# Four conditioning pieces in two slots of FS, outside the FFN's weight ring

### What is the reference?

```python
def adaln(cond, w, b):                      # (n, D) -> (n, 6, D): shift, scale, gate for mixer and FFN
    m = jax.nn.silu(cond) @ w + b
    return m.reshape(cond.shape[0], N_MOD, D_MODEL)

def swiglu(h, w_gate, w_up, w_down):
    return (jax.nn.silu(h @ w_gate) * (h @ w_up)) @ w_down

for i in range(DEPTH):                      # D_MODEL 1024, D_FF 2816
    mp, ms = adaln(c_ctx[None, :], mod_w[i], mod_b[i]), adaln(c, mod_w[i], mod_b[i])
    ...                                     # layer 0: op, os_ = rglru_mixer(...), layer 1: chunk_mlp_mixer(...)
    xp = xp + mp[:, 2] * op
    xs = xs + ms[:, 2] * os_
    hp = rmsnorm(xp, norm_ffn[i]) * (1.0 + mp[:, 4]) + mp[:, 3]
    hs = rmsnorm(xs, norm_ffn[i]) * (1.0 + ms[:, 4]) + ms[:, 3]
    xp = xp + mp[:, 5] * swiglu(hp, ffn_w_gate[i], ffn_w_up[i], ffn_w_down[i])
    xs = xs + ms[:, 5] * swiglu(hs, ffn_w_gate[i], ffn_w_up[i], ffn_w_down[i])
```

### What was edited?

The four pieces of the FFN gate's conditioning leave the ring. They are loaded by a stream of their own (B) on the POOL queue, two at a time, into the second half of FS, and tile 1's first four op pieces, which use the same place, wait until the PE has read all four. The PLAN texts of PE, ACT, DVE and POOL are new between tile 0's op and tile 1's op; in all the PE has 184 instead of 193 matmuls nobody reads there.

```diff
 def ffn_pieces():
-    out, c = [], CBASE[3]
+    out, c = [], CBASE[4]
...
-        mods = {0: 4, 2: 8, 4: 8, 5: 8}.get(s, 0)
+        mods = {2: 8, 4: 8, 5: 8}.get(s, 0)
...
+FRING.lay([("c", k) for k in range(20, 24)], ["fa", "fb"])
 FPIECES = ffn_pieces()
...
 PLAN pe, from tile 0's op on:
-F6 P F2 M Z2 M Z4 M Z3 M Z5 F Z6 M2 Z13 P Z8 M Z3 F Z3 M Z3 F Z3 P M2 P F5 P F2 P F2 P M2 F M2 Z9 M Z3 M Z2 F2 D F M2 Z4 F M2 Z2 F2 D F Z6 F M2 Z9 M Z3 M Z3 M Z3 M F3 D Z10 M
-Z2 D M Z18 F2 P Z8 F2 Z5 F7 Z27 P Z26 F8 P8
+F6 P D Z3 M D M Z8 F M2 F M2 Z19 F P M2 Z11 P D Z4 M P M P D F Z3 F P Z3 D P Z5 F Z12 M Z2 M Z3 F Z3 M Z2 M Z4 F Z2 M Z3 M Z3 F Z3 F Z13 F3 M F M3 F4 M3 F M2 F M F3 M2 F3 Z36 P
+F11 Z26 P Z16 F8 P8
 PLAN pool:
-W R8 W2 R2 W10 R9 K4 R3 W2 R4 W8
+W R8 W2 R2 B2 W5 B2 W5 R4 K4 R2 W2 R6 W8
...
+        slot.update({"fa": FS[:, 0:4, TT:2 * TT], "fb": FS[:, 4:8, TT:2 * TT]})
...
+        def pool_gate(e):
+
+            for kc in range(4):
+                name, _, prev = FRING.at[("c", CBASE[3] + kc)]
+                if prev is None:
+                    e.wait_ge(S["ms_ok"], n_c(0, 7))
+                else:
+                    sem, v = piece_done(prev)
+                    e.wait_ge(S[sem], v)
+                e.dma_start(out=slot[name], in_=d_modc[1, kc].rearrange("p (a n) -> p a n", n=512)).then_inc(S[name], 16)
+                yield
...  pool_small:
                 if key == ("o", 1, 0):
-                    e.wait_ge(S["ms_ok"], n_c(0, 7))
+                    e.wait_ge(S["c_mm"], CBASE[4])
```

More of the change, by code:

```diff
@@ L334 @@
         D Z28 D Z45 D Z22 D Z2 P Z6 D Z22 D Z22 D Z22 D Z8 D Z13 P7 M P M P3 M3 P M P M3 P M4 P7 M2 P M3 P M2 Z3 M3 D Z17 D Z38 D Z6 M Z2 M Z3 M Z3 M Z3 M Z3
-        M Z3 M Z2 M3 D Z25 D Z23 D Z14 M Z18 D Z5 M Z5 P M3 D Z9 D F D F M D F M F D P7 D P M P M P D P M P D M P M3 P M2 P M2 P M F6 P F2 M Z2 M Z4 M Z3 M
-        Z5 F Z6 M2 Z13 P Z8 M Z3 F Z3 M Z3 F Z3 P M2 P F5 P F2 P F2 P M2 F M2 Z9 M Z3 M Z2 F2 D F M2 Z4 F M2 Z2 F2 D F Z6 F M2 Z9 M Z3 M Z3 M Z3 M F3 D Z10 M
-        Z2 D M Z18 F2 P Z8 F2 Z5 F7 Z27 P Z26 F8 P8 Z5 F P8 M2 P F4 Z5 F P F4 P F P F P M2 F P M2 F P M2 F P M2 F M2 F5 M F P M2 F M2 F P M2 F P M2 P M F3 P
@@ L338 @@
[L338 to L341, removed]
@@ L342 @@
-        M F75 M F18 M F105 M F26
+        M Z3 M Z2 M3 D Z25 D Z23 D Z14 M Z18 D Z5 M Z5 P M3 D Z9 D F D F M D F M F D P7 D P M P M P D P M P M P M3 P M2 P M2 P M F6 P D Z3 M D M Z8 F M2 F M2
+        Z19 F P M2 Z11 P D Z4 M P M P D F Z3 F P Z3 D P Z5 F Z12 M Z2 M Z3 F Z3 M Z2 M Z4 F Z2 M Z3 M Z3 F Z3 F Z13 F3 M F M3 F4 M3 F M2 F M F3 M2 F3 Z36 P
+        F11 Z26 P Z16 F8 P8 Z5 F P8 M2 P F4 Z5 F P F4 P F P F P M2 F P M2 F P M2 F P M2 F M2 F5 M F P M2 F M2 F P M2 F P M2 P M F3 P F P M2 F P M2 F P M2 F
@@ new lines @@
+        M2 D F M2 F3 P F M2 F P M2 F M2 F P M2 F P M2 F2 D F3 M2 F P M2 F M2 F P M2 Z6 M P M F P D F3 P M2 F M2 F P M2 F P M2 F P M2 F P D F3 P M F M2 F M2 F
+        M2 F M3 F D F3 D F M2 F M2 F M2 F M2 D F5 D F D F3 M6 F12 M10 F3 M F18 M3 F2 M2 F2 D F24 M F2 D F6 M2 F D F7 M3 F2 D F9 D M2 F2 D F3 D F5 D F D F5 D
+        F5 M3 F2 D F6 M3 F2 D F6 M8 D F M3 F M F2 M2 F M F M F M F M2 F M D F2 M3 D F M F2 M2 D M F M F2 M F M2 F M D F D M F M F6 M3 F2 M15 F3 M F15 M F32 M
+        F16 M2 F7 M5 F M14 F M2 F M F M F M F M2 F M F2 M2 F M F M F M F M2 F M F2 M3 F M F2 M2 F M F M F M F M F5 M3 F2 M15 F3 M F14 M F75 M F18 M F105 M
@@ L343 @@
+        F26
     """,
     "act": """
-        S N7 M55 N3 M N M3 N M N2 M2 N2 M N2 M N M N M24 N M N2 M4 N M2 N M N M N M N M N M N M N M N M N M6 F2 M2 F M2 F M10 F M4 F2 M4 F M4 N4 M3 N M2 N2 M
-        N2 M N2 M N22 M N2 M N4 F V F V M2 F M2 V M2 F V M6 F M3 F M F M3 F M4 V M4 V M7 V M2 V M7 F M4 F M F M4 F M2 V M5 V F M4 F M F M2 F M4 F M5 V M3 V M
-        F M F M4 F M2 V M5 V F M3 V M F M2 V F M2 F M27 F N F6 N3 F2 N F N2 F N3 F N15 F N2 F N3 F3 N8 F N2 F N3 F2 N M N F N3 F N3 F N F M3 F3 M2 F5 M3 F4
@@ L348 @@
-        M3 F4 M8 F M F M F M10 F3 N4 F2 N F N2 F N3 F N4 F N3 F3 N13 F N F2 N2 F N3 F N4 F N3 F3 N M F N3 F N3 F N2 F M18 F M F M2 F M10 F4 N4 F N F N2 F N2
-        F N3 F N4 F N F2 N F N2 F N2 F N3 F N F12 N4 F N2 F N F N2 F5 N F30 N4 F2 N F4 N12
+        S N7 M55 N3 M N M3 N M N2 M2 N2 M N2 M N M N M27 N M2 N2 M2 N M2 N M6 N M2 N M2 N M2 N M2 N M2 N3 F M2 F M11 F M3 F M F M F M2 F M2 N2 M N M2 F N M5
+        N29 M N2 M N4 F V F V M2 F M2 V M2 F V M6 F M3 F M F M3 F M4 V M4 V M7 V M2 V M7 F M4 F M F M4 F M2 V M5 V F M4 F M F M2 F M4 F M5 V M3 V M F M F M4
@@ L350 @@
+        F M2 V M5 V F M3 V M F M2 V F M2 F M27 F N F6 N3 F2 N F N2 F N3 F N15 F N2 F N3 F3 N8 F N2 F N3 F2 N M N3 F N3 F N2 F2 M3 F3 M2 F5 M3 F4 M3 F4 M8 F M
+        F M F M10 F3 N4 F2 N F N2 F N3 F N4 F N3 F3 N13 F N F2 N2 F N3 F N4 F N3 F3 N M F N3 F N3 F N2 F M18 F M F M2 F M10 F4 N4 F N F N2 F N2 F N3 F N4 F N
+        F2 N F N2 F N2 F N3 F N F12 N4 F N2 F N F N2 F5 N F30 N4 F2 N F4 N12
     """,
     "dve": """
-        S N8 D2 N6 P7 M P3 M P5 M P3 M P2 M10 P3 M P M20 D M N D N M N6 M D P3 M D P2 M P M P M P M P M P M P M5 F4 P F M F M2 F M F M3 P M2 P M N2 M N P N P
@@ L353 @@
[L353 to L360, removed]
@@ L361 @@
-        N F2 C3 F C F C F C F C2 F2 N2 F N F2 N F N2 F N F N F46 C F4 C F C F3 C F C F3 C3 F2 N5 F N F2 N F2 N F C2 F C F C2 F C F C2 F4 N4 F N F N F N F N
-        F91 C F2 C F C F C F C2 F C F C F2 N3 F N F2 N F N F N F N F13 N F N F2 N F2 N13
+        S N8 D2 N6 P7 M P3 M P5 M P3 M P2 M10 P3 M P M20 D M N D N M N6 M D P3 M D P2 M P M P M P M P M P M P M5 F4 P F M F M3 P M F M F M P M4 P2 N2 P M P2
+        N P N D P2 M D N M2 N M N M N M2 F M F M2 F M F M P2 M3 F M F2 M F M F M F M F M F M F M F M F3 M F M F N F N F N F N2 F N F N2 M8 N2 F N2 F N2 F N2
@@ new lines @@
+        F5 P N2 P N4 P N2 P F3 P F P F P F2 P M F M F2 M2 F M F2 M F P F M F M P F M2 F P F2 M P M F P M F M F M P F M3 F2 M2 F P F2 M F M P M F M F M2 P F2
+        M2 F M F2 M F2 P F M2 F P M2 F M2 P F M F2 P F M F P M F M3 P F2 M3 F M F2 P F2 M F2 M3 F2 M F2 M F M F M F2 M2 F M F M F3 D M F D M F M2 F M2 F M4 C
+        M2 F12 M2 C2 M4 C2 M4 C3 F4 N2 F N F N F N F N2 F N F2 C F C F C F C F C F C F C F C F3 M2 F N F N2 M N2 M F N F N F N F2 C F2 C3 F C F C2 F C F2 N5
+        F N3 F2 C F2 C3 F C F C2 F C N2 F N3 F N F N2 F26 D F D F26 M8 F M6 F M2 F M3 F M F M5 F M2 F M2 F M5 F M3 F M F M6 F M2 F M2 F M5 F M3 F M F M2 F M5
@@ new lines @@
+        F M D M F D M2 F M2 F M2 F M2 F M F M F2 M5 F2 M3 C M4 C2 M4 C2 M4 C3 F4 N2 F N F N F N F N2 F N F C F2 C3 F C F C F C F C F4 N F N F N F N F N F N F
+        N F2 N F2 C F C F C F C F C4 F2 N2 F3 N F N F N F N2 F N F C F2 C3 F C F C F C F C F2 N2 F N F N2 F N F N2 F4 M9 F M F M5 F M2 F M3 F M4 F M3 F M F
+        M2 F M4 F M4 F M2 F M4 F M3 F M2 F M5 F M2 F M2 F M2 F M4 F M3 F M2 F M4 F M F M F M F M F M3 F M F M3 C M4 C2 M4 C2 M4 C2 F C F2 N2 F N F2 N F N2 F
+        N F N F2 C3 F C F C F C F C2 F2 N2 F N F2 N F N2 F N F N F46 C F4 C F C F3 C F C F3 C3 F2 N5 F N F2 N F2 N F C2 F C F C2 F C F C2 F4 N4 F N F N F N F
@@ L363 @@
+        N F91 C F2 C F C F C F C2 F C F C F2 N3 F N F2 N F N F N F N F13 N F N F2 N F2 N13
     """,
     "pool": """
-        S4 R8 L8 W6 K3 R6 K6 W R8 W2 R2 W10 R9 K4 R3 W2 R4 W8 K R2 K W2 R2 W R4 W2 K W R3 K R W3 R3 W2 K W R3 W3 K R3 W4 R3 W R8 X6 W3 R2 W5 R17 W2 R5 W R9 W
-        R3 W2 R3 W2 K3 R3 K R2 K2 R2 K R2 K R2 W8 R16 W8 K3 R2 K R K R K R K R K W5 R24 X2 R2 X2 R2 X R2 X R6 X R2 X R2 X R2 X
+        S4 R8 L8 W6 K3 R6 K6 W R8 W2 R2 B2 W5 B2 W5 R4 K4 R2 W2 R6 W8 K R2 K W2 R2 W R4 W2 K W R3 K R W3 R3 W2 K W R3 W3 K R3 W4 R3 W R8 X6 W3 R2 W5 R17 W2
@@ L367 @@
+        R5 W R9 W R3 W2 R3 W2 K3 R3 K R2 K2 R2 K R2 K R2 W8 R16 W8 K3 R2 K R K R K R K R K W5 R24 X2 R2 X2 R2 X R2 X R6 X R2 X R2 X R2 X
     """,
@@ L377 @@
         "fin_ok l_mm l_sq l_st l_rs").split()
-LANDS = (RF + ["rg%d" % i for i in range(4)] + ["hs0", "hs1", "rm0", "rm1", "rm2", "rt1", "rt2", "rt3"] + ["fs%d" % i for i in range(4)]
+LANDS = (RF + ["rg%d" % i for i in range(4)] + ["hs0", "hs1", "rm0", "rm1", "rm2", "rt1", "rt2", "rt3"] + ["fs%d" % i for i in range(4)] + ["fa", "fb"]
          + ["ptab", "x0", "x1", "x2", "x3"] + ["xq%d" % i for i in range(8)] + ["wl%d" % i for i in range(10)]
@@ L1634, in _ @@
         def _(e):
-            weave({"S": pool_setup(e), "K": pool_diag(e), "R": pool_ring(e), "L": pool_lru(e), "W": pool_small(e), "X": pool_late(e)}, PLAN["pool"])
+            weave({"S": pool_setup(e), "K": pool_diag(e), "R": pool_ring(e), "B": pool_gate(e), "L": pool_lru(e), "W": pool_small(e), "X": pool_late(e)}, PLAN["pool"])
         @block.sync
```

### Where does the old version spend its time?

The page is one execution under the profiler, slowest core; times in us unless marked ns, Lnnn a source line. Parts: engine busy times, 40 slices in busy tenths (PEclk is TensorE's granted clock), DMA queues, the critical chain, the costliest instruction groups (busy, mean ns, idle before and its releaser), DMA issues.

```text
span 1503.7 us, 22299 instructions; the slowest of 8 cores (1492.9 to 1503.7 us)
## 1 busy us (share of the span) xinstructions
PE 1440.6 (96%) x7123; PEld 674.7 (45%) x7123; DVE 960.1 (64%) x1421; ACT 645.8 (43%) x863; POOL 192.7 (13%) x345
## 2 busy tenths in 40 slices
PE   5998989999999799989999999999999999999997
PEld 4463434444444345334444444444444444444444
DVE  0587876767768658643339958827967537643457
ACT  2598966668787215640121125652116113201024
POOL 4200121122111110011111110011100001101000
PEclk9999999999999999999999999999999999999999
DMA  9996669357366974357463454352324536984403
GB/s 172 169 193 103 123 107 188 50 103 119 60 102 117 209 126 85 57 97 124 87 113 70 85 84 72 68 87 42 49 43 77 89 53 125 182 135 79 76 1 113
DMA packets 50066, 151.70 MB, mean 101 GB/s; under 512 B 5410, under 2 KB 11298, under 8 KB 49444
## 3 DMA queue, kind: packets, MB, share of 16 engines
q0 software_dynamic: 44032, 129.12, 51.7%
q1 hardware_dynamic: 5924, 21.15, 4.5%
HBM read 270.94 MB, written 8.42 MB: 186 GB/s over the span
## 4 chain that ended last, share of the span: by engine, by line
PE 84%; DMA 8%; issue 3%; ACT 2%; DVE 2%; POOL 0%; DVEq 0%; ACTq 0%; POOLq 0%
PE pb L874 37%; PE pb L889 19%; PE pb L739 6%; PE pb L809 4%; PE pb L625 4%; DMA ringF<-ffn_u 3%; PE pb L789 3%; PE pb L692 3%; PE pb L553 2%; DMA ringF<-ffn_d 2%; PE pb L845 2%; PE pb L706 1%; PE pb L644 1%; DMA ringF<-modw 1%; PE pb L592 1%
## 5 line engine op out<-in xcount | busy, mean ns | idle before, releaser
L874 PE MATMUL pb<-h,ringF 128*128 128x512 bf16 x2624 | 587.1, 381 | 20.6 <-DMA ringF<-ffn_u 15.3
L874 PEld LDWEIGHTS pb<-h,ringF 128*128 128x128 bf16 x2624 | 255.6, 98 | 335.4 <-issue 37.0
L889 PE MATMUL pb<-FS,ringF 128*128 128x512 bf16 x1312 | 297.2, 383 | 3.4 <-DMA ringF<-ffn_d 3.4
L997 ACT ACTIVATE tff<-pb 128x512 f32<-128x512 f32 x176 | 104.5, 595 | 420.2 <-PE pb L874 415.2
L1426 DVE SCALAR_TENSOR_TENSOR tff<-tff,pb 128x512 f32<-128x512 f32 x176 | 120.3, 683 | 151.9 <-ACT tff L997 151.8
L1437 DVE SCALAR_TENSOR_TENSOR x_fm<-pb,modT,x_fm 128x512 f32<-128x512 f32 x200 | 148.9, 748 | 106.1 <-PE pb L889 105.3
L889 PEld LDWEIGHTS pb<-FS,ringF 128*128 128x128 bf16 x1312 | 127.7, 99 | 158.4 <-issue 12.2
L1430 DVE TENSOR_TENSOR FS<-tff,pb 128x512 bf16<-128x512 f32 x176 | 120.3, 684 | 77.8 <-PE pb L874 76.0
L948 ACT ACTIVATE h<-x_fm 128x1024 bf16<-128x1024 f32 x76 | 76.7, 1048 | 106.6 <-DVE x_fm L1333 69.2
L1165 DVE SCALAR_TENSOR_TENSOR tmpn<-x_fm,amod,rstd 128x512 f32<-128x512 f32 x120 | 86.4, 746 | 24.7 <-ACT rstd L960 21.9
L974 ACT ACTIVATE h<-tmpn,modT 128x512 bf16<-128x512 f32 x120 | 83.4, 718 | 30.9 <-DVE tmpn L1165 30.7
(11 more groups left out here) (208 smaller groups left out, 1499.6 us busy)
## 6 DMA issues: line engine op xcount, KB each, us to landing
ringF<-ffn_g POOLq DMA_DIRECT2D x45, 512.0 KB, 6.4
ringF<-ffn_u POOLq DMA_DIRECT2D x45, 512.0 KB, 7.0
ringF<-ffn_d POOLq DMA_DIRECT2D x36, 512.0 KB, 7.4
ringF<-modw POOLq DMA_DIRECT2D x34, 512.0 KB, 9.4
x_fm<-xin SPq DMA_DIRECT2D x4, 2048.0 KB, 13.4
yout<-x_fm SPq DMA_DIRECT2D x12, 512.0 KB, 5.8
ringM<-lru_in POOLq DMA_DIRECT2D x20, 256.0 KB, 6.1
ringF<-ffn_d POOLq DMA_DIRECT2D x12, 384.0 KB, 5.8
```

Source lines behind the costliest of these rows:

```text
L874: mm = e.matmul(banks[b], lhsT=wv[:, kc, u.j % 2 * 128:(u.j % 2 + 1) * 128], rhs=h[:, kc, tsl(u.tt)], start=(kc == 0), stop=(kc == KC - 1))
L889: mm = e.matmul(banks[b], lhsT=wv[:, jj, u.m % 2 * 128:(u.m % 2 + 1) * 128], rhs=FS[:, jj, tsl(u.tt % 2)], start=(jj == 0), stop=(jj == u. ...
L997: e.activation(out=tff[:, 1 + u.n % 3, :], in_=banks[u.use % 4], func=AF.Tanh, scale=0.5).then_inc(S["f_tanh"], 1)
```

### How fast was the old version?

| what | before |
|---|---|
| median of 3 runs | 1503.56 us |
| the profiled execution | 1505.06 us, span 1503.7 us (slowest core), 1492.9 us (fastest core) |
| PE busy | 1440.6 us, 96% |
| of it matmuls that nobody reads (L553, x581) | 76.1 us |
| DVE busy | 960.1 us, 64% |
| ACT busy | 645.8 us, 43% |
| chain that ended last | PE 84%, DMA 8%, issue 3%, ACT 2%, DVE 2% |
| of it ringF<-ffn_u, ringF<-ffn_d, ringF<-modw | 3%, 2%, 1% |

### Did it help?

New time over old: 1.0035, so close to no change.

The changed kernel took 1509.96 us (median, 1508.88 to 1511.87) where the kernel before took 1503.56. The ratio is 1.0035 with a 95% interval of 1.0021 to 1.0049, so it is slower: by about 5 us by this ratio, 6.4 by the medians, 7.0 by the mean of the eight cores. (A few executions of these kernels, like the one of 1768.35 us before, are disturbed; ratios and means leave them out.)

A forecast was written before the change was run, and what follows sets the result against it. The prediction took the stretch to be bound by the round trip of the FFN's ring. 10 to 13 us gross, less 3 to 4 us of later FFN start, gave about 8 us net: 1496 us, range 1484 to 1506.

The forecast's parts named there:

- Remove the 8.0 us of idle: Tile 0's FFN ring: removing four pieces ends 8.0 us of PE idle, plus 2 to 5 us; 10 to 13 gross.
- The named waits: PE standing still for the FFN's up pieces and once for the down piece: 2.48 + 1.45 + 2.13 + 1.98 = 8.0 us.
- 3 to 4 us of later FFN start: Tile 0's FFN: two large pieces ahead of its last two op pieces, and early conditioning work, delay it 3 to 4 us.
- 15 us is about the ceiling: Between 185 and 239 us: VectorE busy 38.4 of 54 us, tile 1's op ends on its scan; gain at most about 15.
- Everything behind moves forward with it, losing perhaps a little: Behind the stretch: same work, moves forward with the net gain of about 8 us, perhaps losing a little at weight waits.
- The strongest way to the other side: Tile 1's mixer: later op and VectorE's chain take the whole gain, FFN waits longer, 4 us delay stays: 1508 us.

### Why was the prediction wrong?

The prediction said 1496 us (1484 to 1506), a net gain of 8: 10 to 13 us gained in the FFN's ring, less 3 to 4 us for a later FFN start. Measured were 1509.96 us, a ratio of 1.0035 (1.0021 to 1.0049). Both terms failed: the gain hardly exists, and the price is twice what was set down.

**The main cause.** The four conditioning loads, 2 MB in SBUF in all, now run between 149 and 180 us, in front of tile 0's FFN instead of within it. There they share the DMA engines with tile 0's last two op pieces and, from 163.9 us, with the 2 MB input of tile 2. On core 0 the third piece took 19.0 us to land, the PE waited 3.3 us for it in its fixed order, and ran at a granted clock of 0.52 in the 7 us around the end of that wait (1.2 instead of 2.4 GHz for most of it). With the four loads left out and nothing else changed, the kernel took 1501.46 us, a ratio of 0.9987 (0.9977 to 0.9997): the loads in this place cost 7 to 8 us (7.4 on the mean of the eight cores), as much as the whole slowdown (7.0 on that mean). With the loads kept and only the input of tile 2 held back behind them, it took 1505.72 us (1.0016), which gives back 5 of the 7.4 us; what stays is mostly a wait of 2.1 to 2.6 us for the second piece on four of the cores. The Trainium skill, "DMA: Bandwidth & Descriptors", section "Queues, rings and completion order", says that each DMA engine takes turns, packet by packet, between the queues that have work for it. The run with the input held back agrees: in the changed kernel the input goes out on another queue and 6 us after the third piece, and without it beside them the third piece lands in 12.2 us instead of 19.0. On cores 3 and 5 of the changed kernel, where the input went out only at 169.5 and 168.9 us, the third piece landed in 13.1 and 14.9 us. That a piece was asked for first doesn't protect it.

One part of the price no run separates. In the half of FS each row of a piece is written as four runs of 1 KB, where the ring takes the row in one run of 4 KB. The page of the changed kernel has 2048 more packets under 2 KB and 1536 more in all (before, then after):

```profile
DMA packets 50066, 151.70 MB, mean 101 GB/s; under 512 B 5410, under 2 KB 11298, under 8 KB 49444
DMA packets 51602, 151.70 MB, mean 100 GB/s; under 512 B 5410, under 2 KB 13346, under 8 KB 50980
```

**"Remove the 8.0 us of idle", 10 to 13 us gross: failed, and the larger error.** The named waits did go: the PE's waits on ringF between 150 and 272 us fell from 8.1 us to none on core 0. The idle time didn't: on the mean of the cores it went from 8.6 us to 9.8. Of the new idle, 4.8 us on core 0 are waits for the moved loads and the op pieces behind them, and 4.1 us are waits on ScalarE (0.2 before). The latter belong to the new order, since the kernel without the loads has 3.9 of them, 2.5 where a gate matmul needs a bank that ScalarE frees. Without loads the idle was 5.4 us on the mean. So the ring's relief is worth at most some 3 us of idle even when its price is struck out. The kernel without the loads, which has the free ring and pays nothing for it, reached tile 1's op 4 to 5 us before the kernel before, and was 2 us faster at the end (1501.46 us) and level with it on the mean of the cores (1495.3 against 1495.7). The 8.0 us had been read on the slowest core; on core 1 of the same trace the same stretch holds much less, 5.4 us of idle altogether against 9.8 on core 0.

**"3 to 4 us of later FFN start": mis-sized.** The first FFN product came 11.8 us later on the mean of the cores (190.7 to 202.5 us in the traces). 6.3 us of that are the loads (it comes at 196.2 us without them), the other 5.5 the new order, which puts mixer work of tile 1 in front. That second part is work moved and not lost. What was missing in the sum was the third and fourth piece: only the first two, ahead of the op pieces, were priced. Nor was the input of tile 2 looked at, or the half clock behind a wait.

**"15 us is about the ceiling" by VectorE.** VectorE was busy 42.4 of 54 us and never full, so the ceiling wasn't what bound. What replaces the ring's wait is the next load. In a kernel with the pieces in FS but the order of before, loaded where they hurt nothing, the FFN's eighth product came 4.9 us earlier, but the wait for the first down piece grew from 2.6 us to 5.4 on the mean of the cores. Tile 1's op was only 1.3 us earlier, where two traces of the kernel before differ by 1.2, and the kernel took 1506.03 us (1.0020, 1.0008 to 1.0033). With the four loads left out of that kernel too, the same wait was 5.8 us and the time 1507.22. In both the 2 MB input of tile 3 runs beside the down piece, as it does in the kernel before, where the piece took 20.0 us to land. That this input is what delays it fits the landings but wasn't isolated.

**"Everything behind moves forward with it, losing perhaps a little": the size doesn't hold.** Against the kernel before, the loss shows mostly behind the stretch: in the traces the change is 0.4 and 1.6 us later at tile 1's op, since the loads take back there what the new order gains, and from tile 1's first FFN product to the end it takes 1208.9 us where two traces of before take 1205.1 and 1204.4. In the five variants (without the loads, with the input of tile 2 held back, with small edits of the order near 600 us undone, and the two in the old order) this part takes 1205.5 to 1207.2. About 2 us of it thus go away with the loads, but about as much with those small edits undone (1206.5, in a time of 1508.05 us), and the variants without loads and with the input held back keep the edits; so what the 2 us belong to isn't shown. Another 1 to 2 us arise between 460 and 533 us in every variant: the stretch between two fixed FFN products takes 69.7 us in both traces of before and 70.9 to 71.8 in the six others. There the PE waits for a gate piece, 4.4 us before and 4.9 to 5.6 in the others. Why that piece is later after any change in front was not found.

**The strongest way to the other side** had been named right in kind, the delay staying and the gain taken by a later wait, at 1508 us. The later wait was not VectorE's chain, though, but the next load.

### What carries over to other kernels?

Taking pieces out of a ring frees its slots, but their bytes must still cross the same DMA engines: before moving loads, list what else is in flight at the new place on every queue, the large input loads above all, and price each piece by a landing seen in such company and not by the median. Removing one wait is a gain only as far as the next load is there in time. Where an engine's order is fixed, a consumer put early turns a slow landing into idle time for everything behind it, so keep such a step late until its load has surely landed. And read a gain off several cores, since the slowest one shows the largest waits.

### What did the runs show of the hardware that was not expected?

On core 0 of the changed kernel a wait of 3.3 us on the PE was followed by a granted clock of 0.52 over 7 us, in which 19 matmuls ran instead of 39. A wait of 1.9 us at 219.65 us was followed by slow matmuls too (eight in 3.06 us instead of 1.89). But this doesn't follow each such wait: on core 6 a wait of 3.20 us at the same place left the clock at 1.00 (179 to 183 us), and the eight matmuls behind it took 1.89 us, where those of core 0 took 3.62:

```profile
179.36 0.40 PE L573 MATMUL pb<-FS,condT 128*32 128x512 bf16 x4 [3.20 <-DMA FS<-modc]
...
180.23 1.89 PE L694 MATMUL pb<-h,x_fm 128*128 128x512 bf16 x8
```

From the start of the wait to the second group of these eight matmuls core 0 took 9.46 us (174.00 to 183.46) and core 6 6.66 (176.16 to 182.82), so the slow clock cost core 0 nearly as much again as the wait.

The eight cores run the same program, but don't stay level. In the second trace of before, tile 1's op comes at 262.6 and 270.6 us on cores 0 and 1, 267.4 and 262.5 on 2 and 3, 265.8 and 270.6 on 4 and 5, 263.0 and 268.3 on 6 and 7: in each pair one core leads by 5 to 8 us, and not always the same one. In the first trace cores 1, 2, 5 and 6 led, by 3.4 to 7.4 us. The changed kernel has 1.6 to 2.8 us between the two, the one with tile 2's input held back 3.2 to 7.9, and the one without the four loads 0.3 to 1.4. The Trainium skill, "HBM Reference", section "Specifications (TRN2)", says that the two cores of a pair share their domain's bandwidth. A leader and a laggard in each pair agree with that; no run here varied it. The time of the kernel is that of the slowest core, 5.0 to 6.8 us above the mean of the eight, so in a single execution it is the laggard's waits that count.
